# Reading the weight places of later expert steps ahead, in a hybrid attention and MoE diffusion step

## The edit

In steps 1 to 8 each of the two engines reads, besides the place of the next step, that of the step nine further on (steps 10 to 17) and keeps both in registers. The place of step 9 is kept as step 8 hands it on, and that of the last step is read once, ahead of the first conditional step. The conditional steps and the last step read nothing. On VectorE the reads of a step now stand behind the copy of piece 5 and ahead of the activation product; before they stood between pieces 4 and 5, and in step 0 behind the copy of the next rows.

```diff
--- before.py
+++ after.py
@@ -1496,7 +1496,7 @@
                     act.wait_ge(used, used_at(n, i - 3))
                     f(parts[1][i % 3], slot[:, i * PIECE:(i + 1) * PIECE], ACT.Copy).then_inc(w_a, 1)
 
-                def step(n, part, last):
+                def step(n, part, following, last):
 
                     if part:
                         part_copy_w(n, part, 3)
@@ -1505,8 +1505,10 @@
                     if part:
                         part_copy_w(n, part, 4)
                         part_copy_w(n, part, 5)
-                    if part and not last:
+                    if part and following is None:
                         following = part_place(n + 1)
+                        if n + NSTEP_MIN - 1 < NSTEP - 1:
+                            ahead[n + NSTEP_MIN - 1] = part_place(n + NSTEP_MIN - 1)
                     for k in range(2):
                         act.wait_ge(b_at, n * 2 + (k + 1))
                         f(acT[:, k, :], (o6, a7)[k][:, 0:P], ACT.Copy).then_inc(b_atc, 1)
@@ -1541,15 +1543,18 @@
                 act.wait_ge(op_mm, L(op_mm) + 2 * NT)
                 act.sem_inc(w_a, NPIECES - 1)
                 rows_copy(1)
+                ahead = {}
                 act.wait_ge(y_fill, 16 * (NSTEP - NSTEP_MIN))
-                part = step(0, None, False)
+                part = step(0, None, None, False)
                 n_more = act.value_load(n_more_s[0:1, 0:1], min_val=NSTEP_MIN - 1, max_val=NSTEP - 1)
                 for n in range(1, NSTEP_MIN - 1):
-                    part = step(n, part, False)
+                    part = step(n, part, None, False)
+                last_part = part_place(n_more)
+                ahead[NSTEP_MIN - 1] = part
                 for n in range(NSTEP_MIN - 1, NSTEP - 1):
                     with act.If(n_more > n):
-                        step(n, part_place(n), False)
-                step(n_more, part_place(n_more), True)
+                        step(n, ahead[n], ahead.get(n + 1, last_part), False)
+                step(n_more, last_part, last_part, True)
 
         @block.gpsimd
         def _(pool):
@@ -2326,14 +2331,15 @@
                     if t == EARLY[l][-1]:
                         m.then_inc(e_hot, 1)
 
-                def step(n, part, last):
+                def step(n, part, following, last):
 
                     if part:
-                        part_copy_w(n, part, 3)
-                        part_copy_w(n, part, 4)
-                        if not last:
-                            following = part_place(n + 1)
-                        part_copy_w(n, part, 5)
+                        for i in range(3, NPIECES):
+                            part_copy_w(n, part, i)
+                    if following is None:
+                        following = part_place(n + 1)
+                        if part and n + NSTEP_MIN - 1 < NSTEP - 1:
+                            ahead[n + NSTEP_MIN - 1] = part_place(n + NSTEP_MIN - 1)
                     ve.wait_ge(b_sil, n + 1)
                     ve.wait_ge(used, used_at(n, 3))
                     for k in range(2):
@@ -2341,8 +2347,6 @@
                         v.tensor_tensor(act_n[:, cols], sil[:, cols], tb5[:, cols], ALU.mult).then_inc(b_act, 1)
                     if not last:
                         rows_copy(n + 2)
-                        if not part:
-                            following = part_place(n + 1)
                         part_copy_w(n + 1, following, 0)
                         if isinstance(n, int) and n == 0:
                             ve.wait_ge(ld_gate, 64 * l + 64)
```

## The computation

```python
def moe(h, router_w, router_b, w_gate, w_up, w_down):   # 640 tokens, D 1024, 16 experts, D_EXPERT 256
    scores = jax.nn.sigmoid(jnp.dot(t, router_w))
    ...                                  # best group of 4 experts, the top 2 inside it
    a = jnp.einsum('td,edf->tef', t, w_gate)
    b = jnp.einsum('td,edf->tef', t, w_up)
    act = jax.nn.silu(a) * b * gates[:, :, None]
    return jnp.einsum('tef,efd->td', act, w_down).reshape(B, L, D)
```

## Baseline

| | us |
|---|---|
| median of three runs | 1088.66 |
| lowest, highest | 1084.25, 1088.91 |
| profiled execution, its own time | 1088.91 |
| its span in the trace | 1086.3 |
| PE busy in the span | 1019.0 (94%) |
| DVE, ACT busy | 621.5, 400.1 |
| PE idle ahead of the gate and up products (L1164), 1168 of them | 10.9, of it 7.6 ended by ACT L1497 |
| weight copies on ACT (L1497), on DVE (L2297) | x138, x138 |

### One profiled run, no edit

One profiled execution on the slowest core, in us unless ns is written; L12 is line 12 of the kernel. 1 busy time (PEld: TensorE's weight loads), 2 busy tenths in 40 slices (PEclk: granted clock), 3 DMA queues, 4 the chain that ended last, 5 costly groups with the idle time before them and its releaser, 6 DMA issues.

```text
span 1086.3 us, 20473 instructions
## 1 busy us (share of the span) xinstructions
PE 1019.0 (94%) x7322; PEld 552.6 (51%) x7323; DVE 621.5 (57%) x1318; ACT 400.1 (37%) x810; POOL 208.8 (19%) x309
## 2 busy tenths in 40 slices
PE   3999998999999989999889999999999988999996
PEld 1566555445544454555436665645554445455542
DVE  0334454556444886766455453656753588677657
ACT  0332224344311115666423322344431113666651
POOL 0123458000000010001043343920000001010013
PEclk9999999899999999999899999999999999999999
DMA  8960005575930559999963000275750057999947
GB/s 347 362 181 1 1 0 191 199 279 213 362 127 20 209 211 408 418 417 416 366 232 108 1 1 1 79 270 197 282 213 20 39 194 297 412 420 418 419 161 273
DMA packets 71627, 237.96 MB, mean 219 GB/s; under 512 B 12192, under 2 KB 27568, under 8 KB 57216
## 3 DMA queue, kind: packets, MB, share of 16 engines
q1 hardware_dynamic: 59600, 195.36, 47.5%
q0 software_dynamic: 6480, 23.60, 6.0%
q10 hardware_dynamic: 5472, 18.12, 4.1%
HBM read 211.53 MB, written 25.53 MB: 218 GB/s over the span
## 4 chain that ended last, share of the span: by engine, by line
PE 78%; DMA 9%; DVE 5%; issue 4%; POOL 2%; SPq 1%; ACT 1%; ACTq 0%; DVEq 0%; POOLq 0%
PE bank L1164 13%; PE pair L1082 12%; PE pair L799 8%; PE pair L1191 7%; PE pair L814 6%; DMA big<-ada_w 5%; PE pair L932 5%; PE pair L831 4%; PE bank L709 4%; PE bank L848 3%; PE bank L968 3%; PE bank L947 2%; PE pair L1130 2%; PE bank L783 2%; DMA y_rows<-big 2%
## 5 line engine op out<-in xcount | busy, mean ns | idle before, releaser
L1164 PE MATMUL bank<-big,actT 128*32 (+2 forms) x1168 | 179.7, 381 | 10.9 <-ACT actT L1497 7.6
L1497 ACT ACTIVATE actT<-big 128x1024 f32 x138 | 144.9, 1056 | 74.6 <-issue 26.3
L1164 PE MATMUL bank<-actT 128*32 128x256 f32 x1840 | 165.8, 383 | 0.0
L1164 PEld LDWEIGHTS bank<-big,actT 128*32 128x32 f32 (+1 forms) x1168 | 99.9, 115 | 88.6 <-issue 29.2
L1082 PE MATMUL pair<-big,actT 128*128 128x512 f32 x320 | 142.7, 598 | 0.0
L2028 DVE TENSOR_REDUCE mx<-pair 128x1 f32<-128x640 f32 x64 | 52.7, 823 | 76.9 <-PE pair L933 76.9
L799 PE MATMUL pair<-big,actT 128*128 128x384 f32 (+1 forms) x320 | 93.7, 447 | 0.2 <-ACT actT L1254 0.2
L1082 PEld LDWEIGHTS pair<-big,actT 128*128 128x128 f32 x320 | 59.0, 190 | 67.8 <-issue 67.6
L1191 PE MATMUL pair<-big 128*32 (+2 forms) x384 | 91.5, 595 | 0.7 <-ACT big L1512 0.7
L1164 PEld LDWEIGHTS bank<-actT 128*32 128x32 f32 x1840 | 87.5, 111 | 0.0
L1191 PE MATMUL pair<-actT,big 128*32 128x512 f32 x368 | 83.5, 595 | 0.0
(11 more groups left out here) (305 smaller groups left out, 1630.2 us busy)
## 6 DMA issues: line engine op xcount, KB each, us to landing
big<-ada_w SPq DMA_DIRECT2D x48, 1024.0 KB, 4.9
big<-w_gate SPq DMA_DIRECT2D x32, 1024.0 KB
big<-w_up SPq DMA_DIRECT2D x32, 1024.0 KB
big<-w_down SPq DMA_DIRECT2D x32, 1024.0 KB
y_rows<-big ACTq DMA_DIRECT2D x24, 512.0 KB, 8.2
big<-w_out SPq DMA_DIRECT2D x4, 2048.0 KB, 13.4
big<-mod_rows SPq DMA_DIRECT2D x16, 512.0 KB, 9.3
h_rows<-big ACTq DMA_DIRECT2D x10, 512.0 KB, 2.6
```

The lines of the kernel that those rows point to most:

```text
L1164: m = mm(dst[lo:lo + m_, 0:DE], xgT[:, k, lo:lo + m_], weights(c, k % 4 * DE, DE), start=(k == 0), stop=(k == DC - 1), tile_position=(0, l ...
L1497: f(parts[1][i % 3], slot[:, i * PIECE:(i + 1) * PIECE], ACT.Copy).then_inc(w_a, 1)
```

## Expected

The prediction took TensorE to be the limit in the expert stage, so a late activation product stalls it. It summed 1088.7 + 12.8 (steps 1 to 8) + 2 (step 0) - 2.5 (last-step loads) = 1101 us, range 1093 to 1107.

## Timing with the edit

New time over old: 1.0052, so slower.

The changed kernel takes 1091.68 us (median of 20 runs, 1087.4 to 1094.15) against 1085.71 us for the kernel before, also a median of 20 runs. The ratio is 1.0052, with a 95% interval of 1.0041 to 1.0063: about 6 us slower. The median of 1088.66 ahead of the prediction came from three runs only. Where a later run is compared with the kernel before, the difference in us is its ratio applied to 1085.71 us; the bare medians differ from that by up to 1 us. The two profiled executions are 1.7 us apart in span (1086.3 and 1088.0), less than the medians, so single waits are compared here rather than whole spans.

The account below looks back on a forecast made before the run.

Parts of the forecast that it names:

- The late product on VectorE: VectorE, steps 1 to 8: two reads behind piece 5 make the activation product 0.8 us late, 12.8 us over 16 steps.
- The term of step 0: VectorE, step 0: its one place read ahead of the activation product costs about 1 us for each layer, 2 us.
- ScalarE's second read hides: ScalarE: its second place ends about when its activation copy is due and hides behind VectorE's lateness; no time added.
- The open steps gain nothing from losing their reads: Open steps: nothing waited for the loads there, so removing them saves no time.
- The loads of the last step are worth 2.5 us: Last step, ScalarE: two loads lie on the chain holding TensorE; removing them gives back 1.25 us per layer, 2.5 us.
- The long stretch behind the skipped steps stays: Behind the skipped steps, ahead of the last step: the long unexplained stretch stays, so no gain was counted for it.

## Review

### Why the prediction was wrong: the cost was right, the gain at the last step was four times what was taken

**The outcome.** The change made the kernel 6 us slower, 1091.68 against 1085.71 us. It is the sum of two effects, each measured alone. The main cause of the loss is the place of the reads on VectorE, 15.5 us; 9.7 us of it came back at the last step of each layer. The prediction was 1101 us, from a base of 1088.7. Its direction and the mechanism of the loss were right. The net was twice the measured one, 12.3 us against 6.0, because the gain was put at 2.5 us. Of the 9.3 us by which 1101 is too high, about 7.2 are this gain and 3.0 the base, which 20 runs put at 1085.7; the loss was taken 0.7 too small.

**The late product on VectorE: right as a mechanism, and in sum.** The step said that two reads of a place (1.24 us each) between the copy of weight piece 5 and the activation product make the product 0.8 us late in 16 steps, and one read in step 0 costs 1 us in each layer, 14.8 us in all. With only these reads added to the kernel before, it took 15.5 us more (ratio 1.0143, 1.0126 to 1.0161), and TensorE's waits for that product rose from 2.6 to 20.3 us. In the changed kernel they are 19.7 us. With the same reads put between pieces 4 and 5 they are 3.5 us, though none of them was left out, and the kernel took 9.7 us less than before (ratio 0.9911). The reads are not dear in themselves; what counts is which instruction stands behind them. That the sum of 14.8 came so near is partly luck. In the profile of the changed kernel steps 1 to 8 of both layers took 10.6 us more, not 12.8, and the two steps 0 took 5.9 more, not 2. The term of step 0 rested on no row. In layer 0 the product there started 1.7 us behind VectorE's last work instead of 0.2 us; TensorE waited 1.4 us for it, and 1.9 us in layer 1, against 0.8 and none; and in layer 0 the granted clock fell to 0.50 behind that wait.

**ScalarE's second read hides: right.** The run with all of ScalarE's extra reads and VectorE's in the old place was 9.7 us faster than the kernel before, and no wait of TensorE for ScalarE's activation copy grew (0.7 us in both).

**The open steps gain nothing from losing their reads: right.** No run took out these reads alone, but in the profiles the five conditional steps that are run took 59.8 us before and 59.7 after. In the kernel before TensorE was busy all the time there (34.99 of 35 us from 1015 to 1050), which leaves nothing to win.

**The loads of the last step are worth 2.5 us: right, but they weren't the gain.** With only the last step's place read ahead the kernel took 2.5 us less (ratio 0.9977, 0.996 to 0.9994).

**"The long stretch behind the skipped steps stays": this is the step that failed.** It went. In the kernel before, ScalarE's queue shows, behind the fifth of the seven branches over steps that aren't run, 4.50 us in layer 0 in which nothing that the profile names is done, and 2.38 us behind the sixth and last in layer 1. In the changed kernel the branches pass with no such stretch, and from the store to the next weight copy it is 1.9 us in place of 7.6. TensorE no longer waits 4.9 and 2.7 us for that copy.

The prediction took the stretch as a fixed cost and gave no reason for it. But the change takes 12 instructions out of every conditional step, from 34 to 22 on ScalarE and from 37 to 25 on VectorE, and the last step lies behind the seven of them skipped in layer 0 and six in layer 1: in layer 0 that is 238 instructions of ScalarE to jump over, and now 154. Two runs bear on it. With the last step's reads gone and the bodies at 34 instructions the stretch was 4.48 and 2.43 us, unchanged. With the reads gone from all conditional steps and the bodies filled up to 34 by waits that are long met, it was back in layer 0 at 4.43 us, and not in layer 1. In the stretch two packets of the instruction queue move, and none while the changed kernel's ScalarE passes its branches.

So the stretch goes with the code that is skipped and not with the reads. Whether it is the length of that code or the place where it puts the code behind it is open. VectorE shows that shorter code alone isn't enough: it had stretches of 4.8 and 2.1 us before, and with 25 instructions in a body still one of 1.4 us in layer 1. That one cost nothing that shows, as the gate and up products of the last step took 7.1 us in both layers. That the stretch is the fetch of the code behind the jump fits the packets and isn't shown beyond them.

The Trainium skill, page Runtime: NRT & Kernel Launch, section Instruction fetch mechanics, has a rule for this: a taken branch whose target is outside of the fetched window has to fetch the target's page by DMA before execution goes on. The trace agrees as far as it goes: the stretch ends after instruction packets have landed, and ScalarE's shorter bodies were without it.

**The clock: a term that was missing.** After the 4.9 us wait in layer 0 the granted clock was 0.50 (1.2 GHz of 2.4) and the last step's 32 products took 3.64 us; in the changed kernel, with no wait ahead of them, it was 1.00 and they took 1.67. That gives back 2.0 us more.

**The sum, redone.** By the runs, 15.5 us of loss (13.7 to 17.5) less 9.7 of gain (7.9 to 11.5) is 5.8 us, measured 6.0; so near a match is within these intervals and no more. The profiles say where both lie. The table has the time from the start of one step's gate and up products on TensorE to the start of the next step's (in the last step to their end), worked out from their starts in the trace, in us, the two layers together:

| | before | changed | before, with VectorE's late reads alone | changed, with VectorE's reads put back |
|---|---|---|---|---|
| steps 0 to 8 | 223.2 | 239.7 | 238.8 | 224.2 |
| the five conditional steps that are run | 59.8 | 59.7 | 61.6 | 60.1 |
| the last steps | 23.9 | 14.2 | 23.8 | 14.2 |

The loss is in the steps that read late, the gain in the last ones. One conditional step of the third kernel took 1.9 us more, which isn't explained. Of its 9.7 us, 7.6 are the waits for ScalarE's copy and 2.0 the clock.

### What to carry to other kernels

A register read costs its engine's queue time even where the engine is idle, so put it between two instructions with slack and never between the last released copy and the product that the bottleneck engine waits for: moving the reads ahead of one copy, and in step 0 behind the product, took the changed kernel from 1091.7 to 1075.7 us. Read far ahead what a conditional block needs, but count the block's instructions too: of the 9.7 us won at the last steps the reads there were 2.5, and filling ScalarE's blocks from 22 to 34 instructions again and VectorE's from 25 to 37 cost 6.9 us, 4.3 of it in the last step of layer 0. When a row of "issue" time holds no instruction, look whether the instruction queue moves packets under it before you call it fixed.

### What the runs showed of the hardware

- A read of one SBUF word into a register of VectorE takes 0.30 us in most cases, and with its register operations 0.61; the two of a place take 1.24 us. They run in the queue while the engine is still copying: before, the read started at 982.3 us beside a copy that had started at 982.26.
- Each skipped branch takes about 0.15 us of ScalarE's queue (0.04 of branch, 0.11 of issue), with one of 0.43 us in each row; the seven of the changed kernel start from 534.8 to 536.0 us. A row of them can hold one stretch of 4.4 to 4.6 us (four kernels, layer 0) or none (two kernels) on the same path.
- Behind the wait of 4.9 us the granted clock was 0.50 for 3.7 us. Behind one of 3.6 us, in the kernel with its blocks filled up, it was 0.79 over the next 2.4 us. The changed kernel, whose steps 1 to 8 wait about 0.9 us each, was granted 1.00 from 402 to 549 us, after 0.50 from 399.6 to 402.2 behind the two waits of step 0.
- VectorE's and ScalarE's queues show nothing done at the same time in layer 0 of the kernel before: from 531.9 to 536.7 and from 532.7 to 537.2 us, with one 8 KB instruction packet at 534.8 and one at 535.6.
